# Prompt attention in fewer, wider units

## The diff under test

At 256 keys (qt = 1) one unit takes both branches of a head, at 128 keys (qt = 0) both branches of two heads; at 384 and 512 keys a unit stays one branch of one head. So there are 52 units instead of 72. The query tiles are taken from the last to the first. Every softmax keeps its own mask, exponential and scaling instruction; a unit's reciprocals, copies and semaphore steps are taken together. The compressed branch is padded from 31 to 32 keys, so that four heads make 128 columns that are turned in one go; its values are laid out in four blocks of 32 rows, one for each head, with zeros elsewhere, and mixed by eight matmuls of 128 columns instead of two of 512.

```diff
+        ATTENTION = []
+        for grp in range(8):
+            j, qt = grp // 4, 3 - grp % 4
+            branches = [(r, br) for r in range(R) for br in range(2)]
+            per = (4, 2, 1, 1)[qt]
+            ATTENTION.append((grp, j, qt, ()))
+            ATTENTION += [(grp, j, qt, tuple(branches[i:i + per])) for i in range(0, 2 * R, per)]
+        N_UNITS, LAG = len(ATTENTION), 4
...
+        def columns_of(qt, z):
+
+            return slice(z * (qt + 1) * P, (z + 1) * (qt + 1) * P)
...
                     for j in range(2):
-                        turn(b6[0:NCP, j * P:(j + 1) * P], vcPt[:, j, :], vp_turned if j else None)
+                        for r in range(R):
+                            ins = pe.matmul(b6[32 * r:32 * r + 32, j * P:(j + 1) * P], vcPt[:, j, :], ident[:, :], start=True, stop=True)
...
-                else:
-                    keys = (qt + 1) * P
+                for z, (r, br) in enumerate(parts):
                     for g2 in range(2):
                         half = slice(64 * g2, 64 * g2 + 64)
-                        ins = pe.matmul(slot[:, g2, 0:keys], qTs[j][half, r, rows], (ksT, kwT)[br][half, j, 0:keys], start=True, stop=True)
+                        ins = pe.matmul(slot[:, g2, columns_of(qt, z)], qTs[j][half, r, rows], (ksT, kwT)[br][half, j, 0:(qt + 1) * P], start=True, stop=True)
...
                 for g2 in range(2):
-                    if w == 0:
-                        for r in range(R):
-                            ins = turn(misc[0:NCP, g2, r * P:(r + 1) * P], pr[:, n % 4, g2, r * NCP:(r + 1) * NCP])
-                    else:
-                        for kt in range(qt + 1):
-                            ins = turn(misc[:, g2, kt * P:(kt + 1) * P], pr[:, n % 4, g2, kt * P:(kt + 1) * P])
+                    for t in range(max(1, len(parts) * (qt + 1))):
+                        ins = turn(misc[:, g2, t * P:(t + 1) * P], pr[:, n % 4, g2, t * P:(t + 1) * P])
...
-                    for g2 in range(2):
-                        ins = pe.matmul(misc[64 * g2:64 * g2 + 64, 2 + grp % 2, :], vcP[:, j, g2 * HD:(g2 + 1) * HD], pT[0:NCP, n % 2, g2, :],
-                                        start=True, stop=False, skip_group_check=True)
+                    for r in range(R):
+                        for g2 in range(2):
+                            ins = pe.matmul(misc[64 * g2:64 * g2 + 64, 2 + grp % 2, r * P:(r + 1) * P], vcP[:, r, j, g2 * HD:(g2 + 1) * HD],
+                                            pT[:, n % 2, g2, 0:P], start=r == 0, stop=False, skip_group_check=True)
...
-                for g2 in range(2):
-                    act.wait_ge(masked, masks_done(n) + g2 - 1)
-                    part = pr[:, n % 4, g2, 0:keys]
-                    activate(part, part, ACT.Exp, exped, bias=negmax[:, n % 4, g2:g2 + 1], scale=-1.0, accum_out=rsum[:, n % 4, g2:g2 + 1])
+                for z in range(len(parts)):
+                    for g2 in range(2):
+                        at = 2 * z + g2
+                        act.wait_ge(masked, masks_after(n - 1) + at + 1)
+                        part = pr[:, n % 4, g2, columns_of(qt, z)]
+                        activate(part, part, ACT.Exp, exped, bias=negmax[:, n % 4, at:at + 1], scale=-1.0, accum_out=rsum[:, n % 4, at:at + 1])
...
-                k, keys = (NCP, SEQ) if w == 0 else (P, (qt + 1) * P)
-                activate(pT[0:k, n % 2, :, 0:keys], misc[0:k, 0:2, 0:keys], ACT.Copy, p_ev[0])
+                wide = max(1, len(parts) * (qt + 1)) * P
+                activate(pT[:, n % 2, :, 0:wide], misc[:, 0:2, 0:wide], ACT.Copy, p_ev[0])
```

More of the change, by code:

```diff
@@ L110, in shape_constants @@
     c["causal"] = np.where(x[None, :] - (SEQ - P) <= i[:, None], 0, NEG)
-    cm, cv = np.zeros((P, 4, NCP)), np.zeros((P, 4, NCP))
+    cm, cv = np.full((P, 4, 32), NEG), np.zeros((P, 4, NCP))
     for t in range(4):
         ok = (np.arange(NCP) * 16 + 31)[None, :] <= (P * t + i)[:, None]
-        cm[:, t], cv[:, t] = np.where(ok, 0, NEG), ok
+        cm[:, t, 0:NCP], cv[:, t] = np.where(ok, 0, NEG), ok
     c["cmp_mask"], c["cmp_valid"] = cm.reshape(P, -1), cv.reshape(P, -1)
@@ L311, in build_program @@
         cosO, sinO, rt = sb("cosO", [P, NT, 8]), sb("sinO", [P, NT, 8]), sb("rt", [P, 4, NT * 32])
-        kcP, vcP, vcPt = sb("kcP", [P, 2, NCP]), sb("vcP", [NCP, 2, P]), sb("vcPt", [P, 2, NCP])
+        kcP, vcP, vcPt = sb("kcP", [P, 2, 32]), sb("vcP", [P, R, 2, P]), sb("vcPt", [P, 2, 32])
         O1 = place["at"]
@@ L320, in build_program @@
         causal = sb("causal_sb", [P, SEQ])
-        cmask, cvalid = sb("cmask", [P, 4, NCP]), sb("cvalid", [P, 4, NCP])
+        cmask, cvalid = sb("cmask", [P, 4, 32]), sb("cvalid", [P, 4, NCP])
         cmx, crs = sb("cmx", [P, 2, R]), sb("crs", [P, 3, 2, R])
         xsO = sb("xsO", [P, DC, NS], at=R0 + 87808)
-        negmax, rsum, rscale = sb("negmax", [P, 4, 2]), sb("rsum", [P, 4, 2]), sb("rscale", [P, 4, 2])
+        negmax, rsum, rscale = sb("negmax", [P, 4, 8]), sb("rsum", [P, 4, 8]), sb("rscale", [P, 4, 8])
         qT0 = sb("qT0", [P, R, SEQ], at=HL_AT)
@@ L552, in sample_heads, with softmaxes, masks_after, exps_after @@
             return dst, src[:, :, j, g2, 0:R, :].rearrange("p b r n -> p r b n")
[L555 to L569, removed]
+        ATTENTION = []
[6 more added lines that the diff above has]
+        N_UNITS, LAG = len(ATTENTION), 4
+        FIRST_OF = [min(n for n in range(N_UNITS) if ATTENTION[n][0] == grp) for grp in range(8)] + [N_UNITS]
+        def softmaxes(n):
+            return 2 * len(ATTENTION[n][3])
+        def masks_after(n):
+            return sum(max(1, softmaxes(k)) for k in range(n + 1))
+        def exps_after(n):
+            return sum(softmaxes(k) for k in range(n + 1))
+        def recips_after(n):
+            return sum(softmaxes(k) > 0 for k in range(n + 1))
+        def columns_of(qt, z):
+            return slice(z * (qt + 1) * P, (z + 1) * (qt + 1) * P)
         def score_slot(n):
@@ L1328, in _ @@
                     for j in range(2):
-                        turn(b6[0:NCP, j * P:(j + 1) * P], vcPt[:, j, :], vp_turned if j else None)
+                        for r in range(R):
+                            ins = pe.matmul(b6[32 * r:32 * r + 32, j * P:(j + 1) * P], vcPt[:, j, :], ident[:, :], start=True, stop=True)
+                    order(ins, vp_turned)
             meet(pe, order, 3)
             def scores(n):
-                j, qt, w, r, br = attention_unit(n)
+                _, j, qt, parts = ATTENTION[n]
                 slot = score_slot(n)
                 if n >= 2:
-                    pe.wait_ge(masked, masks_done(n - 2))
+                    pe.wait_ge(masked, masks_after(n - 2))
                 else:
@@ L1343, in scores @@
                 rows = slice(qt * P, (qt + 1) * P)
-                if w == 0:
+                if not parts:
                     for r in range(R):
@@ L1347, in scores @@
                             half = slice(64 * g2, 64 * g2 + 64)
-                            ins = pe.matmul(slot[:, g2, r * NCP:(r + 1) * NCP], qTs[j][half, r, rows], kcP[half, j, :], start=True, stop=True)
-                else:
-                    keys = (qt + 1) * P
+                            ins = pe.matmul(slot[:, g2, r * 32:(r + 1) * 32], qTs[j][half, r, rows], kcP[half, j, :], start=True, stop=True)
+                for z, (r, br) in enumerate(parts):
                     for g2 in range(2):
                         half = slice(64 * g2, 64 * g2 + 64)
-                        ins = pe.matmul(slot[:, g2, 0:keys], qTs[j][half, r, rows], (ksT, kwT)[br][half, j, 0:keys], start=True, stop=True)
+                        ins = pe.matmul(slot[:, g2, columns_of(qt, z)], qTs[j][half, r, rows], (ksT, kwT)[br][half, j, 0:(qt + 1) * P], start=True, stop=True)
                 order(ins, s_done)
             def turn_probs(n):
-                _, qt, w, _, _ = attention_unit(n)
-                pe.wait_ge(scaled, exps_done(n) + n // 9 + 1)
+                _, _, qt, parts = ATTENTION[n]
+                pe.wait_ge(scaled, masks_after(n))
                 if n:
@@ L1368, in turn_probs @@
                 order(ins, p_turned)
             def mix_values(n):
-                j, qt, w, r, br = attention_unit(n)
-                grp = n // 9
+                grp, j, qt, parts = ATTENTION[n]
                 pe.wait_ge(p_ev[n % 2], n // 2 + 1)
-                if w == 0:
+                if not parts:
                     if grp >= 2:
                         pe.wait_ge(o_lo, grp - 1)
-                    for g2 in range(2):
-                        ins = pe.matmul(misc[64 * g2:64 * g2 + 64, 2 + grp % 2, :], vcP[:, j, g2 * HD:(g2 + 1) * HD], pT[0:NCP, n % 2, g2, :],
-                                        start=True, stop=False, skip_group_check=True)
-                else:
+                    for r in range(R):
+                        for g2 in range(2):
```

(89 more changed lines are left out.)

## What the kernel has to compute

```python
def cmp_attend(q, qpos, kc, vc):
    ...
    s = jnp.einsum('bngrd,bmgd->bngrm', q, kc).astype(jnp.float32) * ATTN_SCALE
    p = jax.nn.softmax(jnp.where(valid, s, NEG), axis=-1) * valid
    o = jnp.einsum('bngrm,bmgd->bngrd', p.astype(q.dtype), vc)
...
    p = jax.nn.softmax(s.reshape(shp[:4] + (-1,)), axis=-1).reshape(shp).astype(q.dtype)
    o = jnp.einsum('bgqrkl,bgqkld->bgqrd', p, vg)
...
    p = jax.nn.softmax(s, axis=-1).astype(q.dtype)
    return jnp.einsum('bqgrk,bkgd->bqgrd', p, kv[:, :, 1])
...
    o = gates[:, :, 0, ..., None] * o_c + gates[:, :, 1, ..., None] * o_s + gates[:, :, 2, ..., None] * o_w
```

## Where the time went without the edit

| what | before |
|---|---|
| time, median of three | 1583.51 us |
| the profiled execution's time | 1584.15 us |
| its span in the profile | 1582.5 us |
| TensorE busy | 1533.3 us (97%) |
| VectorE busy | 843.9 us (53%) |
| ScalarE busy | 673.1 us (43%) |
| GpSimd busy | 232.2 us (15%) |
| chain that ended last: TensorE's share | 87% |

### Profiler output for the unedited kernel

One profiled execution on the slowest core, in us unless ns is written; L12 is line 12 of the kernel. 1 busy time (PEld: TensorE's weight loads), 2 busy tenths in 40 slices (PEclk: granted clock), 3 DMA queues, 4 the chain that ended last, 5 costly groups with the idle time before them and its releaser, 6 DMA issues.

```text
span 1582.5 us, 29501 instructions
## 1 busy us (share of the span) xinstructions
PE 1533.3 (97%) x12117; PEld 1382.2 (87%) x12117; DVE 843.9 (53%) x1350; ACT 673.1 (43%) x1281; POOL 232.2 (15%) x578
## 2 busy tenths in 40 slices
PE   8999998999999999999999999989999999999998
PEld 7799988699999999997677656568989999999997
DVE  4855453557642567527424566652187661467623
ACT  5222134455532455424422556654455542355422
POOL 3000000200000000111014345441200000000010
PEclk9999999999999999999999999999999999999999
DMA  6322227122223322232324330004212223322221
GB/s 224 107 82 74 87 86 182 46 80 80 83 86 90 107 80 71 79 108 55 136 90 113 144 101 1 2 25 123 80 55 80 83 70 105 106 81 80 71 81 57
DMA packets 180882, 138.05 MB, mean 87 GB/s; under 512 B 11584, under 2 KB 164448, under 8 KB 180720
## 3 DMA queue, kind: packets, MB, share of 16 engines
q1 hardware_dynamic: 173408, 115.36, 25.2%
q0 software_dynamic: 7376, 21.38, 4.7%
HBM read 127.88 MB, written 13.01 MB: 89 GB/s over the span
## 4 chain that ended last, share of the span: by engine, by line
PE 87%; DVE 5%; ACT 3%; issue 2%; DMA 1%; POOL 1%; POOLq 0%; SPq 0%; ACTq 0%; DVEq 0%
PE gemm L1214 42%; PE gemm L759 16%; PE gemm L770 10%; PE misc L728 5%; PE gemm L1353 3%; PE misc L1384 2%; ACT wH L1524 1%; PE misc L806 1%; DVE wL L1945 1%; PE misc L952 1%; PE gemm L952 1%; PE misc L943 1%; PE misc L1378 1%; DVE hL L1981 0%; PE misc L1062 0%
## 5 line engine op out<-in xcount | busy, mean ns | idle before, releaser
L1945 DVE TENSOR_TENSOR wL<-raw,wH 128x2048 fp32r<-128x2048 f32 (+1 forms) x106 | 219.7, 2072 | 200.5 <-ACT wH L1524 200.3
L1214 PE MATMUL gemm<-hH,wH 128*128 128x272 f32 x1280 | 267.7, 290 | 1.3 <-ACT rows_out L1524 1.2
L1214 PE MATMUL gemm<-hH,wL 128*128 128x272 f32 x1280 | 264.9, 288 | 0.0
L1214 PE MATMUL gemm<-hL,wH 128*128 128x272 f32 x1280 | 264.0, 288 | 0.0
L1524 ACT ACTIVATE wH<-raw 128x2048 fp32r<-128x2048 f32 (+2 forms) x110 | 186.1, 1692 | 77.5 <-PE gemm L770 40.9
L1214 PEld LDWEIGHTS gemm<-hH,wH 128*128 128x128 f32 x1280 | 200.7, 188 | 2.0 <-issue 1.7
L1214 PEld LDWEIGHTS gemm<-hL,wH 128*128 128x128 f32 x1280 | 201.1, 188 | 0.0
L1214 PEld LDWEIGHTS gemm<-hH,wL 128*128 128x128 f32 x1280 | 200.0, 189 | 0.0
L759 PE MATMUL gemm<-hH,wH 128*128 128x272 f32 (+1 forms) x624 | 132.8, 294 | 1.1 <-issue 0.6
L759 PE MATMUL gemm<-hH,wL 128*128 128x272 f32 (+1 forms) x624 | 130.0, 290 | 0.0
L759 PE MATMUL gemm<-hL,wH 128*128 128x272 f32 (+1 forms) x624 | 129.7, 290 | 0.0
(11 more groups left out here) (414 smaller groups left out, 2685.6 us busy)
## 6 DMA issues: line engine op xcount, KB each, us to landing
raw<-in_f_w_in SPq DMA_DIRECT2D x88, 512.0 KB, 4.9
raw<-in_f_w_out SPq DMA_DIRECT2D x32, 704.0 KB, 4.4
raw<-in_e_w_in SPq DMA_DIRECT2D x12, 1024.0 KB, 5.0
raw<-in_o_w_in SPq DMA_DIRECT2D x10, 1024.0 KB, 5.0
raw<-in_e_w_out SPq DMA_DIRECT2D x4, 1024.0 KB, 5.8
raw<-in_o_w_out SPq DMA_DIRECT2D x16, 256.0 KB, 5.5
pages<-in_cache_cmp POOLq DMA_DIRECT2D x10, 256.0 KB, 3.7
xin<-in_x_prompt SPq DMA_DIRECT2D x4, 512.0 KB, 5.3
```

The costliest lines, as they stand in the source:

```text
L1214: ins = pe.matmul(gemm[odd][:, n, 0:TH], w, x[:, k, n * TH:(n + 1) * TH], start=(k == 0 and part == 0), stop=(k == nk - 1 and part == 2))
L1945: order(dve.tensor_tensor(unit_view(wL, u), unit_view(raw, u), unit_view(wH, u).bitcast(F32), ALU.subtract), lo_ready)
```

## Measured

The kernel now needs 0.75% less time.

The kernel after takes 1570.61 us (median of 6 runs, 1567.71 to 1574.70), the kernel before 1583.49 us (6 runs). The ratio is 0.9925, with a 95% interval of 0.9906 to 0.9944: 12.9 us less.

The account below looks back on a forecast made before the run. TensorE was taken to set the pace in prompt attention. About 15.5 us saved and 4 won back, less 0.7 for extra turns, 3.5 stalls, 3 clock, 3 fill and drain, was called net about 11: 1572.5 us, range 1565 to 1579.5.

Parts of the forecast that it names:

- 15.5 saved: Prompt attention, TensorE: 6.0 us from 128-key units merged by four, 3.9 from 256-key pairs, 5.6 from compressed turns.
- 4 won back: Prompt attention: taking the longest rows first wins back about 4 us of early stalls.
- 10.2 given back: About 0.7 us for six extra turns while projecting, 3.5 of stalls, 3 from a lower clock, some 3 at fill and drain.
- the stalls, the clock, the fill and the drain: Prompt attention: about 3.5 us of stalls at the first half's 128-key group, 3 from lower clock, some 3 at fill and drain.
- The merged units were to save 9.9 us: TensorE, prompt attention: four 128-key units in one save 1.5 us, four times, 6.0; 256-key pairs 0.5, eight times, 3.9.
- 5.6 us: Compressed units on TensorE: two turns (0.37) where there were eight (1.07), 0.7 us saved, eight times.
- 3.5 us of stalls: First half's 128-key group: latency through mask, exponential, scaling and turn nearly fills the four-unit lag; about 3.5 us of stalls.
- The lower clock expected behind it: Behind the stalls at the first half's 128-key group: 3 us more from a lower clock.
- The way to the other side: Prompt attention: four buffers leave too little lead, TensorE stalls over 1.5 us per merged unit, clock falls; about 1590 us; slower 0.04.

## Looking back

### Why the prediction was right

The time was predicted at 1572.5 us (1565 to 1579.5) and is 1570.61: 12.9 us less than before, where 11 were forecast. The terms that I wrote out add up to only about 9.3 us, 15.5 saved, 4 won back and 10.2 given back; 11 was rounded up, in the right direction by luck. The nearness of the sum is in part luck too. Inside prompt attention my terms came to about 10 us (15.5 and 4, less 9.5), and 16.0 were saved there: the stalls, the clock, the fill and the drain, which I had put at 9.5 us without working them out, cost only about 4 (15.5 and the 4.4 us that the order gave alone, less 16.0). Behind prompt attention 2.2 us were lost that I had not foreseen.

**The main cause is the start-up of TensorE's short batches, and it was sized rightly.** TensorE set the pace in prompt attention, busy 174.17 of 182.30 us before and 156.10 of 166.30 after. A batch of turns costs some 0.15 us beside its matmuls (0.37 us for two turns, 0.81 for six, 1.02 for eight), and four 128-key units merged into one take 3.13 us of TensorE where they took 4.64; I had forecast 3.15. The merged units were to save 9.9 us. With the units split again and all else as after, prompt attention took 173.2 us in place of 166.3, the kernel 1579.25 in place of 1570.61, and TensorE was busy 8.8 us longer.

**The compressed heads save matmuls, not start-ups.** I had put them among the short batches' start-ups, at 5.6 us. But a compressed batch is started either way; it has two turns (0.37 us) in place of eight (1.07). TensorE's busy time fell by 4.8 us for it (169.68 to 164.88, with the new order in both). In the whole time this part isn't shown: alone it gave 1582.20 us, no different from before (ratio 0.9992, 0.9972 to 1.0013), and with it alone undone the kernel took 1573.11 in place of 1570.61, with overlapping intervals.

Together TensorE's busy time in prompt attention fell by 18.1 us where 15.5 were forecast; of these I estimate about 4 as the better clock, half of the 8 us fewer at the lower level.

**The parts are not worth their sums.** From 182.3 us, the order alone gave 177.9, with the compressed heads turned together 173.2, with the wide units as well 166.3: 4.4, 4.7 and 6.9 us. The 9.9 us of the wide units became 6.9, the 5.6 of the compressed heads 4.7, and only 1.9 when they came last. Each of these is read from one profile, and two profiles of the kernel before differ by 2.3 us.

**What was lost in between was named on the wrong engine.** I expected 3.5 us of stalls where the first merged 128-key group passes, as the way through mask, exponential, scaling and turn nearly fills the four units of lead, and I priced it by ScalarE: eight exponentials in 4.7 us, 391 + 192 ns each. The timeline of ScalarE after shows a merged 128-key unit in its first group (start us, us, engine, line, operation; columns as in the groups):

```profile
952.75 0.40 ACT L1535 ACTIVATE pr<-pr,negmax 128x128 f32<-128x128 f32 x1
953.06 0.19 ACT L1535 ACTIVATION_READ_ACCUMULATOR pr<-pr,negmax 128x1 f32 x1
953.15 0.39 ACT L1535 ACTIVATE pr<-pr,negmax 128x128 f32<-128x128 f32 x1
...
955.46 0.39 ACT L1535 ACTIVATE pr<-pr,negmax 128x128 f32<-128x128 f32 x1
955.75 0.19 ACT L1535 ACTIVATION_READ_ACCUMULATOR pr<-pr,negmax 128x1 f32 x1
```

The records overlap: an exponential starts every 0.39 us, and the eight end at 955.94, after 3.2 us. But their sums are turned into reciprocals only at 960.01, because VectorE does that behind the masks of the next two units. Its timeline:

```profile
959.67 0.42 DVE L2434 TENSOR_TENSOR pr<-pr,cmx 128x256 f32<-128x256 f32 x1
960.01 0.19 DVE L2446 RECIPROCAL rscale<-rsum 128x8 f32<-128x8 f32 x1
```

Then GpSimd scales the two merged units in one run of 6.87 us, here in its timeline:

```profile
960.31 6.87 POOL L2719 TENSOR_SCALAR pr<-pr,rscale,gN 128x128 f32<-128x128 f32 x16 [1.41 <-DVE rscale L2446]
```

And TensorE waits for it, before the turns of the one and of the other (in brackets the wait and its releaser):

```profile
963.81 1.09 PE L742 MATMUL misc<-ident_sb,pr 128*128 128x128 f32 x8 [1.63 <-POOL pr L2719]
...
967.23 1.09 PE L742 MATMUL misc<-ident_sb,pr 128*128 128x128 f32 x8 [0.25 <-POOL pr L2719]
```

That is 1.9 us of stall where 3.5 were forecast. The lower clock expected behind it did not come there; it came at the end of prompt attention, in the drain, after a wait of 1.97 us for GpSimd:

```profile
1038.79 1.96 PE L742 MATMUL misc<-ident_sb,pr 128*128 128x128 f32 x8 [1.97 <-POOL pr L2719]
```

One line each for two stretches after, first around the first 128-key group, then the end (stretch, length, then busy us and count of PE, PEld, DVE, ACT, POOL; granted clock, DMA share, GB/s):

```profile
957.70:986.40 28.70, 26.82 (x254) 17.48 (x254) 18.48 (x54) 19.45 (x55) 16.22 (x29) 1.00 0.01 2
1024.60:1047.30 22.70, 19.60 (x255) 16.27 (x254) 11.92 (x49) 11.93 (x45) 12.81 (x27) 0.92 0.01 1
```

**The order's 4 us were right in size, and in kind with the wide units only.** I called them early stalls. With only the order changed they were not: TensorE idled 8.2 us in prompt attention, before 8.1; its mean clock rose from 0.97 to 1.00 and its busy time fell by 4.5 us. In the new kernel they mostly were: with the order alone undone, prompt attention took 170.6 us in place of 166.3, TensorE idled 12.9 us in place of 10.2 and was busy 1.6 us longer.

**Not foreseen:** behind prompt attention 2.2 us were lost again (524.5 us to the end in place of 522.3). In the sample attention that follows, the last row load took 4.87 us in place of 3.73, TensorE waited 3.1 us for it in place of 2.0, and turns behind it took 1.64 us in place of 1.09; the granted clock had a mean of 0.66 in the 5 us behind this wait, and of 1.00 before the change. With the compressed heads alone turned together, prompt attention was 5.4 us shorter, but 4.2 us more were left behind it (the load took 5.48 us), and the whole time was no different from before. Why the load is later stays open.

**The way to the other side did not happen:** I had feared that the merged units leave too little lead, that TensorE stalls on each of them for over 1.5 us, and that the time is about 1590 us. The merged units do wait for GpSimd, 9.1 us in all against 5.1 before, but that is less than the start-ups saved.

### What to carry to other kernels

Where one engine sets the pace with short batches that are separated by semaphores, read the price of a batch at two or three sizes; the part that doesn't grow is what merging saves, here about 0.15 us for each batch of turns. Then look at what a merged unit does to the engines that work on it piece by piece: here GpSimd still had eight scalings for each merged 128-key unit, the reciprocal came behind the masks of two further units, and about a third of the wide units' saving (9.9 us forecast, 6.9 found) went into waits and clock. Undo the parts one at a time: the order gave 4.4 us alone, the compressed heads 5.4 alone, the wide units 9.9 by the sum, and all three together 16.0.

### What was not expected of the hardware

- An exponential with a sum is two records, 390 and 190 ns, but the next one starts 0.39 us after it: adding up both records overstates the engine's time by half (4.7 against 3.2 us for eight).
- The clock made prompt attention in the kernel before differ by 2.3 us between two profiles: 182.3 us at a mean of 0.97 and 184.6 at 0.95, with TensorE busy 3.0 us longer and idle 0.7 less. All of the difference is in the first 50 us, where TensorE waits between short units.
- A row load behind prompt attention was slower in all five profiles of the new kernel and its variants (4.87 to 6.46 us) than in all three of the old one and of the old one in the new order (3.73 to 4.09). The reason was not found.
